# Layer 1 of a hybrid decoder trunk: values of two superblocks in one PSUM bank, gates of two query tiles in one product

**Profiler page.** The page is one execution under the profiler, slowest core; times in us unless marked ns, Lnnn a source line. Parts: engine busy times, 40 slices in busy tenths (PEclk is TensorE's granted clock), DMA queues, the critical chain, the costliest instruction groups (busy, mean ns, idle before and its releaser), DMA issues.

```text
span 1368.2 us, 26970 instructions; the slowest of 8 cores (1357.8 to 1368.2 us)
## 1 busy us (share of the span) xinstructions
PE 1103.8 (81%) x8362; PEld 506.3 (37%) x8496; DVE 941.2 (69%) x1242; ACT 899.9 (66%) x1447; POOL 590.4 (43%) x556
## 2 busy tenths in 40 slices
PE   2676877887887768688888888988888889877797
PEld 1323333343444425324334344343343433432243
DVE  3780354535555224379999998998999999988833
ACT  2343345436455233398898898988988989889833
POOL 2000053043152222265565565555655655555556
PEclk9998999999998879699999999999999999998799
DMA  9942251061050480610010010100200200040023
GB/s 206 183 72 52 62 175 33 24 198 56 20 177 17 126 180 16 154 24 10 1 32 2 1 32 2 24 10 1 32 2 1 33 1 1 2 160 26 1 93 154
DMA packets 58233, 82.02 MB, mean 60 GB/s; under 512 B 15568, under 2 KB 44496, under 8 KB 58096
## 3 DMA queue, kind: packets, MB, share of 16 engines
q1 hardware_dynamic: 40640, 61.06, 14.6%
q0 software_dynamic: 17456, 19.24, 9.5%
HBM read 70.04 MB, written 20.45 MB: 66 GB/s over the span
## 4 chain that ended last, share of the span: by engine, by line
PE 34%; ACT 18%; DVE 18%; issue 16%; POOL 5%; SPq 4%; DMA 4%; ACTq 1%; DVEq 0%; another core or an unknown queue 0%; POOLq 0%
PE ps L668 7%; DVE arena L1392 6%; PE ps L837 5%; ACT arena L1138 4%; ACT ps L1153 4%; ACT arena L1147 4%; PE ps L830 4%; SPq L465 4%; DVE arena L1248 3%; PE ps L924 2%; PE ps L936 2%; PE ps L913 2%; PE ps L890 2%; PE ps L787 2%; POOL arena L643 2%
## 5 line engine op out<-in xcount | busy, mean ns | idle before, releaser
L623 POOL TENSOR_TENSOR arena<-arena 128x512 f32<-128x512 f32 (+1 forms) x296 | 373.7, 1263 | 320.8 <-DVE arena L1382 243.2
L1392 DVE TENSOR_TENSOR arena<-arena,ps 128x1024 bf16<-128x1024 f32 (+1 forms) x296 | 355.5, 1201 | 16.4 <-ACT ps L1153 14.7
L1138 ACT ACTIVATE arena<-ps 128x1024 f32<-128x1024 f32 x288 | 292.7, 1016 | 1.0 <-PE ps L896 1.0
L1382 DVE SCALAR_TENSOR_TENSOR arena<-arena 128x512 f32<-128x512 f32 (+1 forms) x296 | 229.5, 775 | 43.0 <-ACT arena L1138 37.7
L1153 ACT ACTIVATE ps<-ps 128x512 f32<-128x512 f32 (+1 forms) x296 | 170.9, 577 | 81.0 <-PE ps L913 36.2
L837 PE MATMUL ps<-arena 128*128 128x512 bf16 (+1 forms) x814 | 200.8, 370 | 19.2 <-DMA arena<-w 9.1
L668 PE MATMUL ps<-arena 128*128 128x512 bf16 (+3 forms) x830 | 176.5, 362 | 35.8 <-ACT arena L1060 16.6
L1147 ACT ACTIVATE arena<-arena 128x512 bf16<-128x512 f32 x288 | 178.9, 621 | 0.1
L936 PE MATMUL ps<-arena 128*64 128x256 bf16 x1152 | 133.2, 291 | 26.4 <-DVE arena L1392 19.0
L668 PEld LDWEIGHTS ps<-arena 128*128 128x128 bf16 x840 | 84.7, 103 | 118.4 <-issue 58.6
L890 PE MATMUL ps<-arena 64*128 64x256 bf16 x1152 | 116.5, 282 | 8.0 <-issue 2.0
(11 more groups left out here) (129 smaller groups left out, 1381.9 us busy)
## 6 DMA issues: line engine op xcount, KB each, us to landing
arena<-x SPq DMA_DIRECT2D x32, 512.0 KB, 5.7
arena<-w POOLq DMA_DIRECT2D x13, 1024.0 KB, 15.6
hd<-arena SPq DMA_DIRECT2D x17, 512.0 KB, 3.0
arena<-hd SPq DMA_DIRECT2D x16, 512.0 KB, 9.8
out<-arena SPq DMA_DIRECT2D x16, 512.0 KB, 2.7
arena<-arena SPq DMA_DIRECT2D x32, 135.0 KB, 3.1
arena<-wout POOLq DMA_DIRECT2D x2, 2048.0 KB, 26.4
x1d<-arena SPq DMA_DIRECT2D x12, 256.0 KB, 2.9
```

What stands on the lines that cost most here:

```text
L623: e.tensor_tensor(out=sx[g % 2][0:p, :, 0:w], in0=e_sb[g % 4][0:p, :, 0, 0:w], in1=e_sb[g % 4][0:p, :, 1, 0:w], op=ALU.add).then_inc(s_s, 1)
L1138: e.activation(out=e_sb[g % 4], in_=zs.rearrange('p (s r q) -> p s r q', s=2, r=2), func=AF.Exp).then_inc(s_e, 1)
L1382: e.scalar_tensor_tensor(out=eb[0:p, :, 1, 0:w], in0=eb[0:p, :, 0, 0:w], scalar=1.0, in1=eb[0:p, :, 1, 0:w], op0=ALU.add, op1=ALU.mult).th ...
L1392: e.tensor_tensor(out=out, in0=e_sb[g % 4][0:p, :, :, 0:w], in1=X.unsqueeze(2).to_broadcast([p, 2, 2, w]), op=ALU.mult).then_inc(s_a, 1)
```

**Timings so far.**

| what | value |
| --- | --- |
| time, median of 3 runs | 1370.36 us (1369.84 to 1370.57) |
| profiled execution, time | 1369.83 us |
| its span, slowest core | 1368.2 us |
| 760 to 940 us, in layer 1 | VectorE busy 164.0 of 180 us, ScalarE 158.6, TensorE 159.0, granted clock 0.99 |
| 540 to 580 us, between the layers | VectorE 14.7 of 40 us, TensorE 24.7, granted clock 0.66 |
| weights, L1392 (VectorE), 128x1024, in 620 to 1300 us | 274 times, 1216 ns each |
| product, L1382 (VectorE), 128x512, same stretch | 271 times, 785 ns each |
| exponential of the sums, L1153 (ScalarE), same stretch | 273 times, 584 ns each; idle before 74.8 us, of it 33.9 for TensorE L913 and 25.7 for VectorE L1392 |

**Reference program.**

```python
def stick_breaking_attention(q, k, v):
    ...
        z = jnp.einsum('bqhd,bkhd->bhqk', qp[:, i * BLOCK:kend], kp[:, :kend]).astype(jnp.float32) * scale
        ...
        log_beta = jax.nn.log_sigmoid(z)
        log_1m = jnp.where(valid, jax.nn.log_sigmoid(-z), 0.0)
        after = lax.cumsum(log_1m, axis=3, reverse=True) - log_1m
        a = jnp.where(valid, jnp.exp(log_beta + after), 0.0)
        outs.append(jnp.einsum('bhqk,bkhd->bqhd', a.astype(v.dtype), vp[:, :kend]))
    ...

def stick_breaking_mixer(h, w_in, w_out):
    ...
    q, k, v, g = _split(h @ w_in, SB_SPLITS)
    ...
    return (o.reshape(b, l, SB_WIDTH) * jax.nn.silu(g)) @ w_out
```

**Modification.** Six of the nine value groups of a pair of heads become three groups of two superblocks each: the two are projected in two successive steps into the two halves of bank 7, and one copy of 512 columns takes both out after the second. The seventh value group and the two late ones stay single. Query tiles 2n and 2n+1 write the two halves of bank 6, and one product of 512 columns with the gate follows after the odd one; the first values of tile 2n wait for the product of the pair before, those of tile 2n+1 wait for none. With three fewer groups, the first pair's projections fill 13 instead of 16 slots of the last chunk of layer 0.

```diff
+GROUPS = ([('k', n) for n in range(3)] + [('g', n) for n in range(3)] + [('q', n) for n in range(3)] + [('vv', n) for n in range(3)]
+          + [('v', 6)] + [('v', 7), ('g', 3), ('q', 3), ('k', 3), ('k', 4), ('v', 8)])
-NEARLY = 16
+NEARLY = 13
...
-                if kind == 'v':
-                    nk = 128 if n < 8 else 8
+                if kind in ('v', 'vv'):
+                    m, at = (n, 0) if kind == 'v' else (2 * n + hf, 256 * hf)
+                    nk = 128 if m < 8 else 8
                     for r in range(2):
                         for kc in range(8):
-                            m_ = e.matmul(out=bank(bk)[0:nk, r * 128:(r + 1) * 128],
+                            m_ = e.matmul(out=bank(bk)[0:nk, at + r * 128:at + (r + 1) * 128],
...
-                    m_.then_inc(s_pj, 1)
+                    if hf != 0:
+                        m_.then_inc(s_pj, 1)
...
                 if m == j:
-                    pe.wait_ge(s_mix, 8 * c + j)
+                    pe.wait_ge(s_mix, 4 * c + j // 2)
+                q0 = 256 * (j % 2)
...
-                        m_ = e.matmul(out=bank(6)[s * 64:(s + 1) * 64, 0:256], lhsT=v1s[c % 2][:, m, r, s * 64:(s + 1) * 64],
+                        m_ = e.matmul(out=bank(6)[s * 64:(s + 1) * 64, q0:q0 + 256], lhsT=v1s[c % 2][:, m, r, s * 64:(s + 1) * 64],
...
+                elif kind == 'vv':
+                    m_ = e.tensor_copy(out=v1s[st_][:, 2 * n:2 * n + 2, :, :], in_=bank(bk).rearrange('p (m r d) -> p m r d', m=2, r=2))
...
-            def gated(c, j):
-                dv.wait_ge(s_o, values_before(NS * c + STEPS.index((j, 0)) + 1))
-                dv.wait_ge(s_gate, 4 * c + j // 2 + 1)
-                e.tensor_tensor(out=mixT1[:, c, 256 * j:256 * j + 256], in0=bank(6)[:, 0:256], in1=gT1s[c % 2][:, 256 * j:256 * j + 256],
+            def gated(c, n):
+
+                dv.wait_ge(s_o, values_before(NS * c + STEPS.index((2 * n + 1, 0)) + 1))
+                dv.wait_ge(s_gate, 4 * c + n + 1)
+                e.tensor_tensor(out=mixT1[:, c, 512 * n:512 * n + 512], in0=bank(6), in1=gT1s[c % 2][:, 512 * n:512 * n + 512],
                                 op=ALU.mult).then_inc(s_mix, 1)
...
-                if g >= 1 and STEPS[(g - 1) % NS][1] == 0:
-                    gated((g - 1) // NS, STEPS[(g - 1) % NS][0])
+                if g >= 1 and STEPS[(g - 1) % NS][1] == 0 and STEPS[(g - 1) % NS][0] % 2 == 1:
+                    gated((g - 1) // NS, STEPS[(g - 1) % NS][0] // 2)
```

More of the change, by code:

```diff
@@ L134 @@
 CARRY = [sum(1 for _, m in STEPS[:i] if m > 0) for i in range(NS + 1)]
-GROUPS = ([('k', n) for n in range(3)] + [('g', n) for n in range(3)] + [('q', n) for n in range(3)] + [('v', m) for m in range(7)]
-          + [('v', 7), ('g', 3), ('q', 3), ('k', 3), ('k', 4), ('v', 8)])
+GROUPS = ([('k', n) for n in range(3)] + [('g', n) for n in range(3)] + [('q', n) for n in range(3)] + [('vv', n) for n in range(3)]
+          + [('v', 6)] + [('v', 7), ('g', 3), ('q', 3), ('k', 3), ('k', 4), ('v', 8)])
 NG = len(GROUPS)
-NEARLY = 16
-UNITS = [(k, hf) for k, (kind, n) in enumerate(GROUPS) for hf in ((0, 1) if kind in 'gq' or (kind == 'k' and n < 4) else (2,))]
+NEARLY = 13
+UNITS = [(k, hf) for k, (kind, n) in enumerate(GROUPS) for hf in ((0, 1) if kind in ('g', 'q', 'vv') or (kind == 'k' and n < 4) else (2,))]
 UNIT0 = 0
@@ L169, in blocks_of @@
     kind, n = GROUPS[k]
-    return {'g': 4 * n + 5, 'q': 4 * n + 5, 'k': min(4 * n + 5, NB), 'v': min(2 * n + 3, NB)}[kind]
+    return {'g': 4 * n + 5, 'q': 4 * n + 5, 'k': min(4 * n + 5, NB), 'vv': 4 * n + 5, 'v': min(2 * n + 3, NB)}[kind]
 def nslots(it):
@@ L630, in pool_program @@
                         po.wait_ge(s_sig, 12 * c + 3 * n + 3)
-                        po.wait_ge(s_mix, 8 * (c - 1))
+                        po.wait_ge(s_mix, 4 * (c - 1))
                         e.tensor_tensor(out=gT1s[c % 2][:, 512 * n:512 * n + 512], in0=graw[:, 512 * n:512 * n + 512], in1=eg[n % 2],
@@ L825, in project @@
                     pe.wait_ge(s_xn1, blocks_of(k) if blocks_of(k) > 12 else 0)
-                if kind == 'v':
-                    nk = 128 if n < 8 else 8
+                if kind in ('v', 'vv'):
+                    m, at = (n, 0) if kind == 'v' else (2 * n + hf, 256 * hf)
+                    nk = 128 if m < 8 else 8
                     for r in range(2):
                         for kc in range(8):
-                            m_ = e.matmul(out=bank(bk)[0:nk, r * 128:(r + 1) * 128],
-                                          lhsT=xnT1[:, kc, 256 * n + r:256 * n + 2 * nk:2], rhs=w1b[c % 2][:, kc, 256:384],
+                            m_ = e.matmul(out=bank(bk)[0:nk, at + r * 128:at + (r + 1) * 128],
+                                          lhsT=xnT1[:, kc, 256 * m + r:256 * m + 2 * nk:2], rhs=w1b[c % 2][:, kc, 256:384],
                                           start=kc == 0, stop=kc == 7)
-                    m_.then_inc(s_pj, 1)
+                    if hf != 0:
+                        m_.then_inc(s_pj, 1)
                     return
@@ L941, in weighted @@
                             for s in range(2):
-                                e.matmul(out=bank(6)[s * 64:(s + 1) * 64, 240:256], lhsT=v1s[c % 2][0:8, j + 1, rc, s * 64:(s + 1) * 64],
+                                e.matmul(out=bank(6)[s * 64:(s + 1) * 64, q0 + 240:q0 + 256], lhsT=v1s[c % 2][0:8, j + 1, rc, s * 64:(s + 1) * 64],
                                          rhs=a_c[c % 2][0:8, s, rc, 16 * j:16 * j + 16], start=False, stop=False,
@@ L967, in pe_program @@
                     u = 2 * (b - 1) + half
-                    pe.wait_ge(s_mix, 64)
+                    pe.wait_ge(s_mix, 32)
                     if u >= 6:
@@ L1407, in dve_program @@
                 weights(g)
-                if g >= 1 and STEPS[(g - 1) % NS][1] == 0:
-                    gated((g - 1) // NS, STEPS[(g - 1) % NS][0])
+                if g >= 1 and STEPS[(g - 1) % NS][1] == 0 and STEPS[(g - 1) % NS][0] % 2 == 1:
+                    gated((g - 1) // NS, STEPS[(g - 1) % NS][0] // 2)
                 if c < 7 and 0 <= i - UNIT0 < len(UNITS) and UNITS[i - UNIT0][1] != 0:
                     evict(c + 1, UNITS[i - UNIT0][0], 7)
-            gated(7, 7)
+            gated(7, 3)
             for b in range(1, NB):
```

**Estimate beforehand.** Layer 1 steps were taken as bounded by a loop of exponential, VectorE and TensorE, mostly set by VectorE, the fullest engine. Of 8 to 11 us saved there, most of the gates' 4.7 and little from copies gave about 5: 1365.2 us (1360.5 to 1369.5).

**Effect.** Run time stayed within half a per cent, up by 0.43%.

The change made the kernel slower: a median of 1376.94 us over 20 runs against 1370.46 us for the kernel before, ratio 1.0043 with a 95% interval of 1.0033 to 1.0054, or about 5.9 us (4.5 to 7.4). The profiled execution of after took 1373.54 us, 3.7 us over that of before; its slowest core has a span of 1371.9 us. Medians are over all executions of a kernel, whereas ratios and their intervals use only those in the faster of two states that every kernel shows (in the slower one the cores of a die have a lower granted clock), against the kernel before as timed in the same series.

A forecast was written before the change was run, and what follows sets the result against it.

The forecast's parts named there:

- The sizes of the operations: On VectorE: a gate product of 512 columns was assumed to cost the same 683 ns as a 512-column copy from PSUM.
- a chain over TensorE of 2.37 us: Layer 1, steps with values: exponentials start 2.37 us apart, by a chain that runs over TensorE's unit of 0.90 us.
- the copies give little: VectorE's value copies, 42 becoming 21: 3.3 us saved on the engine, but perhaps only 1 to 2 us in time.
- The gates give most of their 4.7 us.: VectorE's gate products in layer 1: 64 become 32, saving 4.7 us, most of it expected as gain in time.
- 1.216 + 0.785 + 0.421 = 2.42 us: VectorE's time in a step with values, set beside the 2.37 us between exponentials.
- The rival that was named: Longer gate delays values and carry in 32 steps: 8.6 us less 4.7 saved, about 1374 us; slower by over 0.2%: 0.08.
- half as many and an even sum: TensorE's waits for a gate, 5.4 us: half as often, about 0.27 us longer each, about even in total.
- half of VectorE's 8.5 us of waits before value copies go: VectorE waits 8.5 us for value projections before its copies; half of these waits were to go, some 3 us.
- packing the first pair's values in layer 0: The first pair's values, packed in layer 0: should cost or give under 1 us.

**Why the prediction was wrong.**

The forecast was a gain of 5 us, to 1365.2 us, with 1360.5 to 1369.5 us as the range. Measured were 1376.94 us, a loss of about 5.9 us. In what follows a step is the time from one weights product on VectorE to the next, as a mean over eight cores and the first seven pairs of heads in one profiled execution of each kernel. A pair has 37 steps, counted from 0; steps 2, 4, 7, 11, 16, 22 and 29 are those behind query tiles 0 to 6, in which their gates stood before the change.

**The main cause.** The fused gate product takes 0.68 us where a single one takes 0.41. After query tiles 3 and 5, in steps 11 and 22, it stands among VectorE operations that follow without a gap: weights, gate, copy and product in step 11, weights, gate and product in step 22. There its extra 0.27 us lengthened the step by 0.27 us: step 11 from 2.66 to 2.93 us, and step 22 to 2.33 us, where it takes 2.06 with the product cut to 256 columns. With the product so cut, which leaves out the gates of half the query tiles, and all else left as in the change, the kernel took 1368.99 us, a ratio to the kernel before of 0.9986 (0.9969 to 1.0003) where the change has 1.0043. The time from the first weights product of layer 1 to the last fell from 729.4 to 724.2 us in the traces. Leaving aside steps 33 and 34, which move with the granted clock (last section), a pair took 0.58 us more than before in the change, and with the cut product as long as before. With the gate half of the change alone the kernel took 1372.47 us, 0.20% more than before.

**What was right.** The sizes of the operations: the fused gate was put at 683 ns and took 679, the paired copy took 689. That steps with values go by a chain over TensorE of 2.37 us held, at 2.36. That the copies give little was nearly right, though the 1 to 2 us of gain did not show: with the value half alone the ratio was 1.0010 (0.9993 to 1.0028).

**The step that failed.** "The gates give most of their 4.7 us." This took VectorE's busy time for time on the path, from a mean of 164.0 busy us in 180. A fused operation doesn't remove time, it moves it: 0.41 us leaves one step and 0.27 us comes into another, and each of the two steps has its own limit.

- Where gates left, after tiles 0, 2, 4 and 6, the whole change got back 0.18, 0.02, 0.00 and 0.13 us per pair of heads, 0.33 us for 4 x 0.415 = 1.66 us of VectorE time. After tile 0 the step itself took 2.06 us with the gate and without (the 0.18 us came in the step behind it): the product (1 + e0) * e1 behind it started earlier and lasted 0.94 instead of 0.67 us, ending 0.54 us after GpSimd's pair sum. After tile 4 that product took 1.40 us in both kernels, ending 0.55 us after GpSimd's gate product. So these two gates had filled a time in which VectorE's next operation is held up without them. The mean of the product rose from 785 to 805 ns, in 620 to 1300 us from 212.8 to 218.9 us, 6.1 us more, which is more than the 4.8 us that the gates gave there.
- Where the long gates stand, steps 11 and 22 paid 0.27 us each in full; after tile 1, 0.05 us; in the corner nothing.
- The forecast also added mean durations to 1.216 + 0.785 + 0.421 = 2.42 us of VectorE in a step with values. The product's mean contains the held time, and each operation starts 0.07 to 0.09 us before the end of the one ahead: from start to start weights, copy and product take 1.13 + 0.33 + 0.60 = 2.06 us, less than the chain's 2.37. So VectorE has time to spare in such a step, and a cheaper copy has nothing to shorten.

The Trainium skill, VectorE: DVE Perf Modes, in its section on the TRN2 errata, says of the SBUF latency, a fixed cost per instruction, that "a single large tile pays it once; many small tiles pay it per-tile". The rows agree for the operation, here with one operand in PSUM and one in the SBUF: 2 x 415 - 679 = 151 ns less per fused pair. A gain in time does not follow from it here.

**The rival that was named** was nearer, but not right in its mechanism; its 1374 us came near by luck. That the gates which vanish had been hidden was right in the main (0.33 of 1.66 us came back), though it still counted their 4.7 us as saved. It had the longer gate delay TensorE's values and the carry in 32 steps. TensorE's wait for the gate did grow, from 5.4 us in 9 waits to 10.2 us in 15, where the forecast had half as many and an even sum. With the gate half alone, though, the step behind each of the two sites stayed as it was (2.03 us; 2.26 and 2.27), and the loss lies between two weights products on VectorE. With the projection unit moved ahead of the values in the whole change, step 11 stayed at 2.93 us and the kernel at 1376.61 us. That order helped in steps 22 to 24, +0.25 to -0.17 us, where long gate, paired copy and unit come together, but it made steps 2 and 12 longer, by 0.50 and 0.72 us.

**That half of VectorE's 8.5 us of waits before value copies go, some 3 us,** was misread. Half would be 4.3, and 4.6 of the 8.5 us stood before the copies of 8 rows that were not paired. The copies of 256 columns had 4.0 us of waits, and the paired ones have 5.4: every second step has no copy, so VectorE arrives early at the next one, waits 0.42 us there for the unit, and then needs 0.69 us. Steps 19 to 21 took 0.26 us more per pair.

**That packing the first pair's values in layer 0 costs or gives under 1 us** held: from the last variance of the convolution to the first weights, 53.44 us in the four kernels with packed values and 52.70 in the three without (means over cores and kernels), 0.7 us more.

**What is left open.** In time the two halves add up to 0.30% and the change measured 0.43% (0.33 to 0.54); the interval of the value half is wide enough for the difference. By steps, without 33 and 34, they nearly do: 0.38 us per pair for the gate half and 0.24 for the value half, 0.58 for the change. So in the traces the value half has a share in the loss, offset in its own by 0.36 us of shorter steps 33 and 34; whether that goes with the kernel or with the one execution isn't known. That VectorE's product lasts until GpSimd's operation ends is read from rows; no run took GpSimd's operation away. And a kernel with the gates of tiles 1 and 2, 3 and 4, 5 and 6 fused took 1364.72 us, ratio 0.9940 (0.9920 to 0.9961), but hardly by the gates: its pairs were 0.91 us shorter, and steps 30, 31, 33 and 34 alone gave 1.10, by the two effects told under the last heading. I had expected that time from gates moved out of VectorE's full steps, and that reason fell: the step after tile 3 gave 0.13 us with its follower, steps 22 to 24 nothing, and the step after tile 6 took 0.25 more.

**What to carry to other kernels.**

Fusing two small operations of a full engine saves their fixed cost but puts a longer one into a single step; price each step that loses one and each that gains, by what ends last there, not the sum of busy time. Here a step whose rows on one engine follow without a gap paid an added 0.27 us in full, while one in which the next operation is held up by another engine returned nothing for a removed 0.41 us. The mean duration of an operation can contain time in which it was held, so busy time isn't all work. When partners can be chosen, let the long operation fall where the engine waits anyway, and read the steps behind it for what else shifted.

**What the runs showed of the hardware.**

**VectorE and GpSimd hold each other up.** VectorE's product of two SBUF operands takes 0.67 to 0.69 us alone, and 0.94, 1.40 and 1.65 us where GpSimd's operation on the SBUF was running when it started; in all three it ended 0.54 to 0.55 us after GpSimd's. On all eight cores of the kernel before, 620 to 1300 us, 619 such products began while GpSimd had more than 0.13 us to go, and each ended 0.545 to 0.555 us after GpSimd; the other 1536 took 0.67 to 0.70 us. With the start the other way round, GpSimd's product took 1.74 instead of 1.27 us and VectorE's 0.69. In the kernel before, such a hold makes four steps of each pair 3.2 to 3.3 us long; a shift that let VectorE start 0.1 us ahead of GpSimd in one of them made it 2.03 us. The gate, with bank 6 as one of its two operands, took 0.41 us beside GpSimd's sum. The Trainium skill, SBUF — State Buffer, in its section on the two separate sides, states that a VectorE operation with two SBUF inputs and a GpSimd operation that reads the SBUF contend for a shared pair of ports, which is an exclusive lock for a whole instruction, and the one that starts second blocks. The rows agree.

**One step runs at half the clock in some pairs.** Step 33, near the end of a pair of heads, lasts 2.6 us in some pairs of the kernel before and 3.7 to 3.8 in others: 24 of 48 (pairs 2 to 7, eight cores). The mean granted clock over the step is 0.54 to 0.64 in all 24 long ones and 1.00 in the 24 short ones. Over 3.3 us are 15 of 48 with the change, 12 and 6 with its gate and value halves, and none with the gates of tiles 1 and 2, 3 and 4, 5 and 6 fused. A slow one and the stretch ahead of it, in the kernel before (us, busy us of TensorE, weight load, VectorE, ScalarE and GpSimd, granted clock, DMA share, GB/s):

```profile
935.90:938.00 2.10, 1.13 (x18) 0.64 (x17) 2.10 (x5) 1.80 (x4) 1.27 (x1) 1.00 0.00 0
938.00:941.60 3.60, 3.36 (x52) 2.24 (x53) 2.22 (x4) 1.89 (x4) 1.27 (x1) 0.53 0.00 0
```

The granted clock is 0.53 in the second, near the lower of its two levels, 1.2 GHz, after a stretch in which TensorE was busy for 1.13 of 2.1 us with a unit of 16 columns. It explains none of the loss, since the change has fewer of these steps than the kernel before.
